# A two-block transformer kernel: expert weights fetched and tokens routed inside the last projection, and one reordering of the cross queries

## The chip, the cores and the metric

The kernel runs on one core of one Trainium2 chip. The metric is the device time in microseconds, the median of several runs. A core has a matrix engine (PE; its weight loads are a row of their own, PEld), a vector engine (DVE), an activation engine (ACT), a general engine (POOL), a queue engine that only issues transfers here (SP), and 16 DMA engines. Each engine works through its own list of instructions in order and waits at semaphores for the others.

## The reference

Two blocks in a row, in 32-bit floating point, on 1024 rows (tokens) of 1024. The second block ends in cross attention and a mixture of experts, which are what the change touches:

```python
    q = _rmsnorm((u @ w_q).reshape(b, s, CROSS_HEADS, CROSS_DIM), qn)
    sc = jnp.einsum('bshd,bmhd->bhsm', q, k).astype(jnp.float32) * (CROSS_DIM ** -0.5)
    pr = jax.nn.softmax(sc, axis=-1).astype(v.dtype)
    o = jnp.einsum('bhsm,bmhd->bshd', pr, v).reshape(b, s, d)
    return o @ w_out
...
    xf = _rmsnorm(h, norm_g).reshape(t, d)
    p_group = jax.nn.softmax(xr @ w_group.astype(f32) + b_group.astype(f32), axis=-1)
    g_sel = jnp.argmax(p_group, axis=-1)
    e_logits = (xr @ w_expert.astype(f32) + b_expert.astype(f32)).reshape(t, N_GROUPS, EXPERTS_PER_GROUP)
    top_p, top_i = lax.top_k(jax.nn.softmax(e_logits, axis=-1), TOP_K)
...
        hid = jax.nn.silu(xb @ w_gate[e]) * (xb @ w_up[e])
        return hid @ w_down[e]
```

There are 4 groups of 8 experts, each token takes one group and two experts in it, and each expert has three matrices of 2 MB.

## The kernel before

The 1024 rows are 8 tiles of 128. A 32-bit product is made of three passes: rows and weights are each cut into a high part (by ACT, a copy to the short format) and a low part (by DVE, the difference), and PE adds high x high, high x low and low x high in one bank of PSUM (`mm3`). A column block is 512 wide, so one row tile against 1024 x 512 weights is 24 products.

**Cross attention** (`pe_cross`, `act_cross`, `dve_cross`). `pe_q(t, n, a, b)` makes the queries of tile t and heads 2n, 2n + 1 in bank n, in eight steps a to b along the contraction. Tile 0 has both halves made first; the second half's last four steps need weight halves that ACT and DVE cut (`act_cw`, `dve_cw`) after the last tiles of the projection ahead. ACT sums the squares of each head (`act_q`), DVE normalises into CQ (`dve_q_norm`, which also frees the bank), PE turns the heads, ACT copies the turned heads to CQT, and `pe_scores` multiplies them with the keys. Between these steps of tile t PE makes pieces of the queries of tile t + 1. The semaphore `cq_mm` counts finished query halves, `cq_ok` normalised ones.

**Last projection** (`project("co2", ...)`). It runs over two column halves; in the second it takes tiles 0 to 2 by half contraction (kh = 0, then kh = 1) and tiles 3 to 7 one after the other. DVE adds each finished tile to the residual rows XRES (`co2_ev`). After each tile a callback of each engine follows: ACT the sum of squares and root, DVE the normalised row into U, SP the two writes of the tile to HBM (`sp_rows_out`: XRES to the output, U to the scratch tensor `xz`, from which the experts gather). PE turns U (`turn_tile`, L192), ACT copies it to RT (L4000), and PE multiplies it with the 36 columns of router weights (`logits`).

**Router** (`dve_route`, `dve_choose`, `pe_route`). After the last product (`co2_mm[32]`) DVE chooses in two calls, tiles 0 to 5 and tiles 6 and 7: maximum and index of the group, mask, two maxima and indices over 32 experts, each as a chain of small operations, each waiting for the one ahead. PE counts the members ahead of each token with products by triangles and ones, DVE builds one-hot matrices (PH, RBV), 16 products of PE (L4420) sort the token numbers into slots, and the last DVE step writes the index of rows for each expert (`idx_ok`). POOL then gathers (L4139) the 128 rows of an expert from `xz`.

**Experts** (`sp_fetch`, `pe_experts`, `act_experts`, `dve_experts`, `pool_experts`). Each expert has six weight pieces of 1 MB. A ring of NR = 8 pieces is filled by SP, in order; piece i waits until piece i - 8 was cut by DVE, and piece 8 also for the first gather. Pieces are cut by ACT (L4124) and DVE (L4129) into four places each, and PE takes 24 products for each of the three matrices. `sp_fetch_first` starts the ring after `co2_mm[32]`: pieces 0 to 3, the rows of tile 7, pieces 4 and 5; pieces 6 and 7 when the last rows have landed.

Of the kernel before, what the change touches and what calls it, by code (L numbers as in the profile page):

```python
# [23 lines left out]
NBLK = 47  # L24
# [87 lines left out]
def program(nc, X, out, cst, scr):  # L112
    ctx = ExitStack()
    with ctx:
# [1283 lines left out]
        def project(tag, x_mm, wd, src, scale_of, areas, first_load, pe_ready, act_ready, dve_ready, dve_evac, evac_done,  # L1398
                    dve_after, act_after, pe_after, order=range(8), third_first=False, begun=None, stands=None, low_in_place=False, lead=None, pe_amid=None):
# [55 lines left out]
            def pe_project():  # L1455
# [5 lines left out]
                for k_, (n, t, kh) in enumerate(steps):  # L1461
# [2304 lines left out]
        def pe_cross():  # L3766
# [152 lines left out]
        BR = bc(2)[:, 0:36]  # L3919
# [49 lines left out]

        def turn_tile(t):  # L3970
            P.wait_ge(*ue_ok[t + 1])
            for hf in range(2):
                P.wait_ge(*rt_ok[2 * (t - 1) + hf + 1 if t else 0])
                for c in range(4):
                    ins = tr(PS[:, hf, 128 * c:128 * c + 128], U[:, t, 512 * hf + 128 * c:512 * hf + 128 * c + 128])
                ins.then_inc(rt_tr.up(), 1)

        def logits_at(t):

            return PS[:, 2 if t < 4 else 3 if t < 6 else 4, 128 * (t % 4):128 * (t % 4) + 36]  # L3980

        def logits(t):
            P.wait_ge(*wr_in[2])
            if t >= 6:
                P.wait_ge(*co2_ev[13])
            P.wait_ge(*rt_ok[2 * t + 1])
            mm(logits_at(t), [(RT[:, k, :], WRT[:, k, :]) for k in range(4)], stop=False)
            P.wait_ge(*rt_ok[2 * t + 2])
            mm(logits_at(t), [(RT[:, k, :], WRT[:, k, :]) for k in range(4, 8)], start=False).then_inc(lg_mm.up(), 1)
# [12 lines left out]
        def co_act_after(t):  # L4002
            A.wait_ge(*co2_ev[row_done(t)])
            act_rms(t, ue_sq, ue_ms, ue_std)
            if t >= 2:
                act_turn_tile(t - 2)

        def co_dve_after(t):
            s_ = ss8[:, t:t + 1]
            V.wait_ge(*ue_sq[t + 1])  # L4010
            dve.tensor_scalar(s_, s_, 1.0 / 1024, EPS2, ALU.mult, ALU.add).then_inc(ue_ms.up(), 1)
# [26 lines left out]
        turn_tile(7)
        act_turn_tile(7)
        logits(7)  # L4040
        close(cq_mm, cq_tr, cs_mm, cp_tr, co_mm, cq_sq, cqt_ok, cp_ok, cq_ok, cb_ok, cr_ok, cpt_ok, co_ok)
        close(*ckv_in, *cq_in)

        W9 = slot(10)
        MH, ML, MR, MX, MTH, MTL = layout(("MH", 2 * SL, F32R), ("ML", 2 * SL, F32R), ("MR", 3 * SL, F32),
                                          ("MX", SL, F32R), ("MTH", 512, F32R), ("MTL", 512, F32R))  # L4050
        MTH, MTL = MTH[:, :], MTL[:, :]
        XB = [bc(0), bc(1)]
        OB = [slot(0)[:, 1024 * i:1024 * i + 1024] for i in range(4)]
        assert CONSTS["ident"][0] == 0
        HID = CT[:, 128:640]
        weg, weu, wed = X["w_e_gate_2"][0], X["w_e_up_2"][0], X["w_e_down_2"][0]
        MXH = [MX[:, 2048 * i:2048 * i + 1024].rearrange("p (c n) -> p c n", c=8) for i in range(2)]
        MXL = [MX[:, 2048 * i + 1024:2048 * i + 2048].rearrange("p (c n) -> p c n", c=8) for i in range(2)]
        IDX = st("idx", NBLK).bitcast(I32)
        GS = st("gs", NBLK)  # L4060
        OVI = st("ovi", NOVF).bitcast(I32)
        NOV = st("nov", 1).bitcast(I32)
# [33 lines left out]

        def raw(i):
            k = i % NR
            return MR[:, 2048 * k:2048 * k + 2048] if k < 6 else slot(1)[:, 2048 * (k - 6):2048 * (k - 6) + 2048]

        def cut_at(x, i):
            return x[:, 2048 * (i % NH):2048 * (i % NH) + 2048]

        def sp_fetch(e, i):
# [6 lines left out]
            else:  # L4113
# [3 lines left out]
            sp.dma_start(raw(i).rearrange("p (k n) -> p k n", k=k // 128),  # L4117
                         src[k * hf:k * hf + k, :].rearrange("(p k) n -> p k n", p=128)).then_inc(e.w_in[i % NR].up(), 16)

        def act_wcut(e, i):  # L4120
            if i < len(e.order):
                A.wait_ge(*e.w_in[i % NR][i // NR + 1])
                A.wait_ge(*e.used[max(i - NH + 1, 0)])
                act.copy(cut_at(MH, i), raw(i)).then_inc(e.w_hi.up(), 1)  # L4124

        def dve_wcut(e, i):
            if i < len(e.order):
                V.wait_ge(*e.w_hi[i + 1])
                dve.tensor_tensor(cut_at(ML, i), raw(i), cut_at(MH, i).bitcast(F32), ALU.subtract).then_inc(e.w_lo.up(), 1)  # L4129
# [192 lines left out]
        main = Experts("e_", [8 * (j % 4) + j // 4 for j in range(32)], 4)  # L4322

        def sp_fetch_first():
            S.wait_ge(*co2_mm[32])
            for i in range(4):
                sp_fetch(main, i)
            sp_rows_out(7)
            for i in range(4, 6):
                sp_fetch(main, i)  # L4330
            S.wait_ge(*res_out[8])
            S.wait_ge(*ue_ok[8])

        sp_fetch_first()
# [7 lines left out]
        wat = [1024]  # L4342

        def wk_(n):
            a = wat[0]
            wat[0] += n
            assert wat[0] <= 4096
            return W9[:, a:a + n]

        def bt(ap, n):  # L4350
            return ap.unsqueeze(2).to_broadcast([128, ap.shape[1], n])

        def rows8(n):
            return wk_(8 * n).rearrange("p (t n) -> p t n", t=8)

        def halfs(ap, k):
            return ap.bitcast(BF16).rearrange("p (k n) -> p k n", k=k)

        io = C("io")
        thr = C("thr")  # L4360
        BX = [128, 16, 32]
        ge_in, ge_ok, dd_in, dd_ok = by_dve("ge_in"), by_act("ge_ok"), by_dve("dd_in"), by_act("dd_ok")
        mem_of, mem_mm, ph_ok, idx_mm, idx_ok = (
            by_dve("mem_of"), by_pe("mem_mm"), by_dve("ph_ok"), by_pe("idx_mm"), by_dve("idx_ok"))
        gt_ok, gr_of, gs_mm, gs_ok = by_dve("gt_ok"), by_pool("gr_of"), by_pe("gs_mm"), by_dve("gs_ok")
# [313 lines left out]
```

## Time and profile before

| | us |
|---|---|
| median of the runs | 2763.07 |
| lowest and highest of 3 runs | 2759.34, 2765.76 |
| span of the profiled execution | 2763.2 |
| PE busy in it | 2647.0 (96%) |
| DVE busy | 1850.2 (67%) |
| ACT busy | 1342.0 (49%) |
| POOL busy | 348.2 (13%) |
| moved by DMA | 451.25 MB |

Times in the rows further down are microseconds from the start of the span. Busy shares are averages over stages with different limits: the experts' stage takes the last 600 us, the part from the first cross query to its begin some 300. An idle time in brackets stands behind the instruction that it precedes, with what ended it.

### The profile page before, as it was taken

How to read it: one execution, taken by the hardware profiler on the slowest of the kernel's cores; microseconds unless marked ns; L12 is line 12 of the kernel's file. 1: busy time of each engine (PE TensorE's matmuls, PEld its weight loads, DVE VectorE, ACT ScalarE, POOL GpSimd, SP SyncE). 2: the span in 40 equal slices, each digit the busy share in tenths (PEclk: the TensorE clock that was granted, in tenths of full speed). 3: DMA queues.
4: the chain of work that ended last, by engine and by line, in shares of the span. 5: the costliest groups of instructions: out<-in, count | busy, mean ns of one | idle time of the engine just before them, and what ended most of it. 6: DMA issues, size and time to landing. Idle time of an engine off the chain costs nothing.

```text
span 2763.2 us, 33234 instructions
## 1 busy us (share of the span) xinstructions
PE 2647.0 (96%) x13274; PEld 2111.2 (76%) x13274; DVE 1850.2 (67%) x2413; ACT 1342.0 (49%) x1919; POOL 348.2 (13%) x222
## 2 busy tenths in 40 slices
PE   7999899998999999999999999999999799999998
PEld 3577666777888888876888877778888688877877
DVE  5777565478776777794453247443344899999998
ACT  3531777434222333354453356344433577777775
POOL 1000460000000000000000000000000265333333
PEclk9999999999999999999999999999999899999999
DMA  8311210023444966623001130210024899999996
GB/s 329 122 62 46 104 47 1 31 98 116 157 152 145 339 210 243 220 104 121 1 31 46 47 122 1 92 61 1 1 71 163 334 367 387 386 378 386 380 378 249
DMA packets 149362, 451.25 MB, mean 163 GB/s; under 512 B 16762, under 2 KB 50840, under 8 KB 124624
## 3 DMA queue, kind: packets, MB, share of 16 engines
q1 hardware_dynamic: 132944, 419.33, 41.2%
q0 software_dynamic: 16256, 29.71, 2.9%
q8 instruction: 107, 1.75, 0.3%
q14 instruction: 55, 0.45, 0.0%
HBM read 411.21 MB, written 62.93 MB: 172 GB/s over the span
## 4 chain that ended last, share of the span: by engine, by line
PE 69%; DMA 12%; DVE 10%; ACT 6%; issue 2%; POOL 1%; SPq 0%; POOLq 0%; DVEq 0%; ACTq 0%
PE PS L181 63%; PE PS L192 5%; DMA MR<-in_w_e_up 4%; DMA MR<-in_w_e_gate 3%; DMA MR<-in_w_e_down 3%; DVE ML L4129 2%; ACT MH L4124 1%; PE PS L643 1%; DMA BC<-xz,ST 1%; DVE BIG L503 0%; ACT BIG L1104 0%; DVE ST L509 0%; DVE WOP L1999 0%; DMA BIG<-in_w_ada 0%; DMA BC<-in_w_ada 0%
## 5 line engine op out<-in xcount | busy, mean ns | idle before, releaser
L4129 DVE TENSOR_TENSOR ML<-MR,MH 128x2048 fp32r<-128x2048 f32 x144 | 329.7, 2302 | 27.3 <-ACT MH L4124 26.4
L181 PE MATMUL PS<-MH,MX 128*128 128x512 f32 x1024 | 322.6, 396 | 11.2 <-DVE ML L4129 8.9
L4124 ACT CAST MH<-MR 128x2048 fp32r<-128x2048 f32 x144 | 275.3, 1914 | 90.5 <-DMA MR<-in_w_e_up 41.9
L181 PE MATMUL PS<-BIG 128*64 128x128 f32 (+12 forms) x1616 | 245.1, 350 | 16.7 <-DVE BIG L4451 4.9
L181 PEld LDWEIGHTS PS<-MH,MX 128*128 128x128 f32 x1024 | 189.9, 189 | 56.5 <-DVE ML L4129 16.6
L181 PEld LDWEIGHTS PS<-BIG 128*64 128x64 f32 (+5 forms) x1616 | 145.1, 165 | 78.2 <-issue 51.9
L181 PE MATMUL PS<-ML,MX 128*128 128x512 f32 x512 | 200.5, 392 | 0.0
L181 PE MATMUL PS<-WOP,T4R 128*128 128x512 f32 x672 | 155.0, 389 | 1.4 <-DVE WOP L2266 1.4
L181 PE MATMUL PS<-T1R,T2R 128*128 128x512 f32 x672 | 154.6, 389 | 0.0
L192 PE MATMUL PS<-CT,BIG 128*128 128x128 f32 (+3 forms) x1016 | 138.4, 275 | 15.1 <-ACT BIG L1332 5.1
L192 PEld LDWEIGHTS PS<-CT,BIG 128*128 128x128 f32 (+3 forms) x1016 | 116.7, 139 | 45.4 <-issue 14.3
L181 PEld LDWEIGHTS PS<-WOP,T4R 128*128 128x128 f32 x672 | 126.0, 188 | 27.9 <-DVE WOP L2266 1.8
L181 PEld LDWEIGHTS PS<-T1R,T2R 128*128 128x128 f32 x672 | 126.2, 188 | 26.2
L4153 POOL DMA_INDIRECT out<-XR,ST x32 | 99.2, 3100 | 268.9 <-DVE XR L4258 268.0
L4129 DVE TENSOR_TENSOR ML<-XR,MH 128x2048 fp32r<-128x2048 f32 x48 | 110.0, 2294 | 9.3 <-ACT MH L4124 9.1
L181 PEld LDWEIGHTS PS<-ML,MX 128*128 128x128 f32 x512 | 96.7, 189 | 20.9
L4124 ACT CAST MH<-XR 128x2048 fp32r<-128x2048 f32 x48 | 91.9, 1914 | 30.6 <-DMA XR<-in_w_e_up 16.2
L181 PE MATMUL PS<-MH,MTH 128*128 128x512 f32 x256 | 102.9, 402 | 1.7 <-DVE MTL L4289 1.7
L181 PE MATMUL PS<-ML,MTH 128*128 128x512 f32 x256 | 100.5, 392 | 0.0
L181 PE MATMUL PS<-MH,MTL 128*128 128x512 f32 x256 | 99.7, 390 | 0.0
L1994 ACT CAST WOP<-BIG 128x1024 fp32r<-128x1024 f32 x40 | 42.1, 1053 | 72.3 <-PE PS L181 62.7
L1999 DVE TENSOR_TENSOR WOP<-BIG,WOP 128x1024 fp32r<-128x1024 f32 x40 | 48.8, 1220 | 40.3 <-ACT WOP L1994 40.3
(645 smaller groups left out, 6026.9 us busy)
## 6 DMA issues: line engine op xcount, KB each, us to landing
MR<-in_w_e_gate SPq DMA_DIRECT2D x50, 1024.0 KB, 19.4
MR<-in_w_e_up SPq DMA_DIRECT2D x48, 1024.0 KB, 18.9
MR<-in_w_e_down SPq DMA_DIRECT2D x46, 1024.0 KB, 19.4
BIG<-in_w_ff SPq DMA_DIRECT2D x32, 1024.0 KB, 7.3
BIG<-fz SPq DMA_DIRECT2D x28, 1024.0 KB, 5.0
fz<-BIG SPq DMA_DIRECT2D x48, 512.0 KB, 2.7
XR<-in_w_e_down SPq DMA_DIRECT2D x18, 1024.0 KB
BC<-in_w_ada SPq DMA_DIRECT2D x32, 512.0 KB, 3.5
```

The lines of the kernel that those rows point to most:

```text
L181: ins = pe.matmul(o, l, r, start=(start and n == 0), stop=(stop and n == len(pairs) - 1), skip_group_check=True)
L192: return pe.transpose(o, i, C("ident")[0:k, 0:k])
L643: ins = pe.matmul(PS[:, t % 4, 0:416], XT[:, k, 128 * t:128 * t + 128], LW[0][:, k, :], start=k == 0, stop=k == 7, skip_group_check=True)
L1994: act.copy(w1_buf(n)[:, 0:1024], w1_src(n)).then_inc(w1_hi.up(), 1)
L1999: dve.tensor_tensor(w1_buf(n)[:, 1024:2048], w1_src(n), w1_buf(n)[:, 0:1024].bitcast(F32), ALU.subtract).then_inc(w1_lo.up(), 1)
L4124: act.copy(cut_at(MH, i), raw(i)).then_inc(e.w_hi.up(), 1)
L4129: dve.tensor_tensor(cut_at(ML, i), raw(i), cut_at(MH, i).bitcast(F32), ALU.subtract).then_inc(e.w_lo.up(), 1)
L4153: gps.indirect_dma_start(out[0], rows_of(e, j), OB[j % NO], None, bounds_check=1023, oob_is_err=False).then_inc(e.o_out[j % NO].up(), 16)
```

## The change

It has four parts.

1. Expert pieces 0 to 3 are fetched inside the last projection: pieces 0 and 1 once the projection's last two weight pieces are cut, pieces 2 and 3 after product 24 (tile 3), whose rows they overwrite. Their places, and with them the whole ring, are laid out anew (`RING`, `HALVES`, `raw`): four of the eight places are interleaved halves in which a partition's 8 KB are four runs of 2 KB. After the last product follow pieces 4 and 5, then tile 7's rows, then 6 and 7 under the same waits as before.
2. The router works on the raw residual rows: the norm's gain is multiplied into the router weights once (`wr_ok`), the row's scale into the logits. So `turn_tile` waits only for `co2_ev`, and it and `logits` come earlier in the projection, also after a tile's first half contraction (`pe_half`). The mean square's scale and addend go into ACT's root, one DVE step less.
3. Tiles 0 to 3 are chosen (`dve_choose_group`, `dve_choose_two`), counted and ranked (`dve_rank`) in DVE's callbacks of tiles 4, 5 and 6; PE's first member products stand behind tile 6 and eight slot products behind the last turn. Tiles 4 to 7 follow after the last product in one call each.
4. In `pe_cross` all of `pe_q(1, 0)` stands ahead of the last four steps of `pe_q(0, 1)`.

```diff
@@ project
+                if sp_after is not None:
+                    sp_after(w_ok)
...
+                    elif n == 1 and pe_half is not None and t >= 3:
+                        pe_half(t)
@@ pe_cross
             pe_q(0, 0)
-            pe_q(0, 1)
+            pe_q(0, 1, 0, 4)
...
                     if t == 0 and n == 1:
-                        pe_q(1, 0, 0, 4)
+                        pe_q(1, 0)
+                        pe_q(0, 1, 4, 8)
                     P.wait_ge(*cq_ok[2 * t + n + 1])
...
-                elif t < 7:
-                    pe_q(t + 1, 0, 0 if t else 4, 8)
+                elif 0 < t < 7:
+                    pe_q(t + 1, 0)
@@ callbacks of the last projection
         def turn_tile(t):
-            P.wait_ge(*ue_ok[t + 1])
+            P.wait_ge(*co2_ev[row_done(t)])
...
+        def co_pe_half(t):
+            if t == 3:
+                logits(1)
+            turn_tile(t - 1)
 
         def co_pe_after(t):
+            if t == 2:
+                logits(0)
+            if 1 <= t <= 2:
+                turn_tile(t - 1)
             if t >= 3:
-                logits(t - 3)
-            if t >= 2:
-                turn_tile(t - 2)
+                logits(t - 1)
+            if t == 6:
+                pe_members_first()
...
+            if t == 5:
+                dve_choose_two(0, 4)
+            if t == 6:
+                dve_rank(0, 4)
+            dve_router_row(t)
+            if t == 3:
+                dve_route_tables()
+            if t == 4:
+                dve_choose_group(0, 4)
@@ ring
+        RING = (4, 5, 0, 1, 2, 3, 6, 7)
+        HALVES = area[1][:, 4 * SL:6 * SL].rearrange("p (c h n) -> p h c n", c=8, h=2)
...
+            k = RING[i % NR]
+            if k < 4:
+                return HALVES[:, k // 2, 4 * (k % 2):4 * (k % 2) + 4, :]
+            return quads(slot(8 if k < 6 else 1)[:, 2048 * (k % 2):2048 * (k % 2) + 2048])
...
+        def co_sp_after(w_ok):
+            for i in range(2):
+                S.wait_ge(*w_ok[3 + i])
+                sp_fetch(main, i)
...
         for t in range(7):
             sp_rows_out(t)
+            if t == 2:
+                S.wait_ge(*co2_mm[24])
+                for i in range(2, 4):
+                    sp_fetch(main, i)
...
         def sp_fetch_first():
             S.wait_ge(*co2_mm[32])
-            for i in range(4):
+            for i in range(4, 6):
                 sp_fetch(main, i)
             sp_rows_out(7)
-            for i in range(4, 6):
-                sp_fetch(main, i)
             S.wait_ge(*res_out[8])
             S.wait_ge(*ue_ok[8])
+            S.wait_ge(*rt_tr[16])
```

**PE in the cross stage**, before: the end of tile 0's queries. L192 are four turns of CQ; products with CXH and CXL as stationary operands are query steps; those with BC are the scores.

```order
L181 MATMUL PS<-CWL,CXH 128x512
L192 MATMUL PS<-CT,BIG 128x128 x4
L181 MATMUL PS<-CXH 128x512
L181 MATMUL PS<-CXH,CXL 128x512
L181 MATMUL PS<-CWL,CXH 128x512
```

Behind tile 0's second set of turns stood twelve products of tile 1's queries, and only then the scores. Now, at the second set:

```order
L181 MATMUL PS<-CXL,CXH 128x512
L181 MATMUL PS<-CXL 128x512
L181 MATMUL PS<-CWL,CXH 128x512
L192 MATMUL PS<-CT,BIG 128x128 x4
L181 MATMUL PS<-BC,BIG 128x256 x8
```

The turns now stand directly behind the last step of the half that they turn, and the scores directly behind the turns.

**PE behind the last product of the last projection**, before. Rows with 36 columns are router products, L192 turns, wide rows from 256 down the counts of members, L4420 the slots.

```order
L181 MATMUL PS<-RWL,RXH 128x512
L181 MATMUL PS<-BC 128x36 x8
L192 MATMUL PS<-CT,BIG 128x128 x8
L181 MATMUL PS<-BC 128x36 x8
L192 MATMUL PS<-CT,BIG 128x128 x8
L181 MATMUL PS<-BC 128x36 x8
L192 MATMUL PS<-CT,BIG 128x128 x8
L181 MATMUL PS<-BC 128x36 x8
L181 MATMUL PS<-BIG 128x256
```

And now (L4215 are the slot products):

```order
L181 MATMUL PS<-RWL,RXH 128x512
L181 MATMUL PS<-BC 128x36 x8
L192 MATMUL PS<-CT,XR 128x128 x8
L4215 MATMUL PS<-CT,BC 128x64 x8
L181 MATMUL PS<-BC 128x36 x8
L181 MATMUL PS<-BC 128x128
L181 MATMUL PS<-BC 128x96
L181 MATMUL PS<-BC 128x64
L181 MATMUL PS<-BC 128x32 x9
L4215 MATMUL PS<-CT,BC 128x64 x8
```

Two turns and two sets of router products have moved ahead of the last product, and so have the wide counts of members and half of the slot products' inputs.

**SP around the last product**, before (the last product is awaited ahead of the first weight piece):

```order
L4022 DMA out<-XR 128x1024
L4024 DMA xz<-BIG 128x1024
L4117 DMA MR<-in_w_e_gate 128x2048 x2
L4117 DMA MR<-in_w_e_up 128x2048 x2
L4022 DMA out<-XR 128x1024
L4024 DMA xz<-BIG 128x1024
L4117 DMA MR<-in_w_e_gate 128x2048 x2
L4117 DMA XR<-in_w_e_up 128x2048 x2
L4117 DMA MR<-in_w_e_down 128x2048 x2
```

And now (pieces 0 to 3 have gone to places ahead of tile 0's and of tile 3's rows):

```order
L4054 DMA out<-XR 128x1024
L4056 DMA xz<-BIG 128x1024
L4118 DMA BIG<-in_w_e_gate 128x4x512 x2
L4054 DMA out<-XR 128x1024
L4056 DMA xz<-BIG 128x1024
L4118 DMA XR<-in_w_e_up 128x2048 x2
L4118 DMA BIG<-in_w_e_down 128x2048 x2
L4118 DMA BIG<-in_w_e_gate 128x4x512 x2
```

Four pieces are gone from here, tile 7's rows stand behind two pieces instead of four, and pieces in interleaved places read 128x4x512.

## Rows read from the trace of the kernel before

**Rows 1.** The page, chain that ended last: shares of the span by engine.
```profile
PE 69%; DMA 12%; DVE 10%; ACT 6%; issue 2%; POOL 1%; SPq 0%; POOLq 0%; DVEq 0%; ACTq 0%
```

**Rows 2.** The chain in order of time: start us, us, what.
```profile
2115.52 0.90 PE PS L192 x8
2116.42 7.20 PE PS L181 x40
...
2153.30 5.55 DMA BC<-xz,ST
...
2369.95 19.48 DMA MR<-in_w_e_gate
```

**Rows 3.** Timeline of PE, 2130 to 2163: start us, us, instruction, [idle ahead <-releaser].
```profile
2132.88 1.98 PE L181 MATMUL PS<-BC 128*128 128x36 f32 x16 [0.25 <-ACT BC L4000]
...
2162.32 1.19 PE L181 MATMUL PS<-MH,MX 128*128 128x512 f32 x2 [1.45 <-issue]
```

**Rows 4.** Windows: us; PE, PEld, DVE, ACT, POOL busy; clock, DMA share, GB/s.
```profile
12.00:56.00 44.00, 41.61 (x155) 17.92 (x156) 30.04 (x71) 17.23 (x34) 2.18 (x5) 0.96 1.05 389
2020.00:2023.50 3.50, 3.50 (x19) 3.31 (x18) 2.60 (x4) 2.26 (x4) 0.00 (x0) 0.61 0.84 269
2133.00:2152.00 19.00, 10.16 (x96) 9.08 (x96) 16.56 (x55) 9.47 (x11) 0.00 (x0) 0.78 0.99 396
2360.00:2715.00 355.00, 346.45 (x1612) 285.47 (x1611) 328.31 (x229) 254.19 (x191) 121.97 (x56) 1.00 1.00 382
```

**Rows 5.** Timeline of PE in the cross stage, tile 0.
```profile
1864.02 0.79 PE L181 MATMUL PS<-CXL,CXH 128*128 128x512 f32 x1 [5.24 <-DVE CWL L3650]
...
1868.32 0.60 PE L192 MATMUL PS<-CT,BIG 128*128 128x128 f32 x4
...
1871.53 0.60 PE L192 MATMUL PS<-CT,BIG 128*128 128x128 f32 x4
...
1874.74 3.61 PE L181 MATMUL PS<-BC,BIG 128*128 128x256 f32 x16
```

**Rows 6.** Timeline of DVE there: the normalising of tile 0's two halves.
```profile
1864.51 0.69 DVE L3860 TENSOR_TENSOR BIG<-PS,ST 128x512 f32<-128x512 f32 x1
...
1870.18 0.69 DVE L3860 TENSOR_TENSOR BIG<-PS,ST 128x512 f32<-128x512 f32 x1
```

**Rows 7.** Timeline of ACT there: squares of the second half, copies to CQT.
```profile
1868.52 0.38 ACT L3808 ACTIVATE CSN<-PS 128x256 f32<-128x256 f32 x1 [3.30 <-PE PS L181]
...
1871.95 1.27 ACT L3835 ACTIVATE BIG<-PS,ST 128x512 f32<-128x512 f32 x2 [2.00 <-PE PS L192]
```

**Rows 8.** Timeline of DVE in the router, 2132 to 2153.
```profile
2132.59 1.29 DVE L4016 SCALAR_TENSOR_TENSOR BIG<-XR,ST,BC 128x1024 f32<-128x1024 f32 x1
...
2134.90 0.51 DVE L4438 TENSOR_TENSOR BIG<-PS,BC 128x72 f32<-128x72 f32 x3 [0.40 <-PE PS L181]
...
2136.91 0.35 DVE L4400 TENSOR_REDUCE BIG<-BIG 128x6 f32<-128x192 f32 x1
...
2142.99 0.22 DVE L4400 TENSOR_REDUCE BIG<-BIG 128x2 f32<-128x64 f32 x1
...
2145.96 0.18 DVE L4462 TENSOR_TENSOR BIG<-BIG 128x32 f32<-128x32 f32 x1
...
2148.72 2.36 DVE L4475 TENSOR_TENSOR BC<-CT,BIG 128x1024 bf16<-128x1024 f32 x2
...
2152.24 0.18 DVE L4483 TENSOR_SCALAR ST<-BIG 128x32 int32<-128x32 f32 x1
```

**Rows 9.** The DMA view: packets in 12 to 56 us; one issue, us to landing.
```profile
DMA packets 8166, 17.13 MB, mean 389 GB/s; under 512 B 565, under 2 KB 1727, under 8 KB 8164
...
BC<-in_norm_ffn POOLq DMA_DIRECT2D x1, 512.0 KB, 4.6
```

**Rows 10.** Timeline of SP: issues of expert pieces 0 and 1, and of 8 and 9.
```profile
2130.06 0.81 SPq L4117 DMA_DIRECT2D MR<-in_w_e_gate  x2
...
2158.87 0.80 SPq L4117 DMA_DIRECT2D MR<-in_w_e_down  x2
```

More of the change, by code:

```diff
@@ new lines, in program, with step, gstep @@
+        GT = bc(3)[:, 768:784]
+        GTR = bc(3)[:, 784:800]
+        GTP = [bc(3)[:, 800 + 8 * i:808 + 8 * i].bitcast(BF16) for i in range(3)]
+        PH2 = PH
+        SC_ = [bc(3)[:, 832 + 48 * i:880 + 48 * i] for i in range(2)]
+        os_, qq, cq, blk, rkm = bc(3)[:, 928:960], wk_(16), wk_(16), wk_(16), wk_(16)
+        RB2 = halfs(bc(3)[:, 0:600], 16)
+        def step():
+            V.wait_ge(*vs.last)
+            return dve
+        def gstep():
+            G.wait_ge(*gs.last)
+            return gps
@@ new lines, in members, with pe_members_first, pe_slots @@
+        def members(s_, n):
+            return MMB[:, 32 * s_:32 * s_ + 32].unsqueeze(1).to_broadcast([128, n, 32])
+        def pe_members_first():
+            P.wait_ge(*mem_of[1])
+            pre = PS[:, 3, 0:256].rearrange("p (t n) -> p t n", t=8)
+            mm(PS[:, 3, 0:256], [(SUB, MMB)])
+            for s_ in range(4):
+                ins = mm(pre[:, s_ + 1:8, :], [(ONEB, members(s_, 7 - s_))], start=False)
+            ins.then_inc(mem_mm.up(), 1)
+        def pe_slots(a, b):
+            for k in range(2):
+                P.wait_ge(*ph_ok[a // 2 + k + 1])
+                for t in range(a, b):
+                    ins = pe.matmul(PS[:, 2, 0:64], PH[:, 8 * k + t, :], RBV[:, 8 * k + t, :], start=(a + k + t == 0),
+                                    stop=(k == 1 and t == 7), skip_group_check=True)
+            return ins
@@ new lines, in dve_choose_two @@
+        def dve_choose_two(a, b):
+            tl = slice(a, b)
+            _, em, _, e32, first, second = chosen(a, b)
+            dve_first_max(em, 32, m1[:, tl], i1[:, tl], e32)
+            dve_one_hot(first, i1[:, tl], 32, ALU.is_equal)
+            step().scalar_tensor_tensor(out=em, in0=first, scalar=NEG, in1=em, op0=ALU.mult, op1=ALU.add).then_inc(vs.up(), 1)
+            dve_first_max(em, 32, m2[:, tl], i2[:, tl], e32)
+            dve_one_hot(second, i2[:, tl], 32, ALU.is_equal)
+            step().tensor_tensor(MMB.rearrange("p (t n) -> p t n", t=8)[:, tl, :], first, second,
+                                 ALU.add).then_inc(mem_of.up(), 1)
@@ new lines, in program @@
+        turn_tile(7)
+        act_turn_tile(7)
+        pe_slots_first()
+        logits(7)
+        MH, ML, MR, MX, MTH, MTL = layout(("MH", 2 * SL, F32R), ("ML", 2 * SL, F32R), ("MR", 3 * SL, F32),
+                                          ("MX", SL, F32R), ("MTH", 512, F32R), ("MTL", 512, F32R))
+        MTH, MTL = MTH[:, :], MTL[:, :]
+        XB = [bc(0), bc(1)]
+        OB = [slot(0)[:, 1024 * i:1024 * i + 1024] for i in range(4)]
+        assert CONSTS["ident"][0] == 0
+        HID = CT[:, 128:640]
@@ L4120, in act_wcut, with cut_at @@
+        MXH = [MX[:, 2048 * i:2048 * i + 1024].rearrange("p (c n) -> p c n", c=8) for i in range(2)]
+        MXL = [MX[:, 2048 * i + 1024:2048 * i + 2048].rearrange("p (c n) -> p c n", c=8) for i in range(2)]
+        NOV = st("nov", 1).bitcast(I32)
+        def cut_at(x, i):
+            return x[:, 2048 * (i % NH):2048 * (i % NH) + 2048]
         def act_wcut(e, i):
@@ L4338, in program @@
             sp_fetch(main, i)
[L4342 to L4360, printed above, removed]
@@ L4424, in act_route @@
+            mm(PS[:, 3, 128:256], [(SUB, MMB[:, 128:256])], start=False)
+            for s_ in range(4, 7):
+                ins = mm(pre[:, s_ + 1:8, :], [(ONEB, members(s_, 7 - s_))], start=False)
+            ins.then_inc(mem_mm.up(), 1)
+            mm(PS[:, 5, 0:32], [(ONEB, MMB[:, 32 * t:32 * t + 32]) for t in range(8)]).then_inc(mem_mm.up(), 1)
+            pe_slots(4, 8).then_inc(idx_mm.up(), 1)
         def act_route():
```

307 lines of the change are left out of this document (148 added, 159 removed).

## The prediction

> **What bounds the kernel now.** I read the page first: matrix work is 69% of the chain that ended last, transfers 12%, DVE 10% [rows 1]. The chain in order of time says where each rules. Up to 2130.06 TensorE leads with no gap: one row tile of the last projection is 0.90 us of turning and 7.20 us of 24 products and 16 router products [rows 2]. From 2130.06, when the last product is done, to 2162.32 the router leads: DVE chooses experts, then the first gather comes (2153.30, 5.55 us) and TensorE starts on the first expert at 2162.32 [rows 2, 3]. From there PE, DVE and ACT lead until 2369.95, and from then on the weight transfers [rows 2]. That last stretch is full: 382 GB/s at a DMA share of 1.00, and TensorE is nearly as busy, 346 of 355 us [rows 4]. So the end moves with whatever moves the entry into the expert stage, and with the rate of the weights.
>
> **Cross queries, the reordering.** Tile 0's second half of queries waits for weight halves: PE resumes at 1864.02 after 5.24 us idle [rows 5]. The change puts tile 1's first-half queries into that hole. But they use bank 0, which is free only when DVE has normalised tile 0's first half: that operation starts at 1864.51, lasts 0.69 and ends at 1865.20 [rows 6], and DVE and ACT get there by an order that the change leaves alone. The turning of that half is queued ahead of them as well and needs the same operation. So PE resumes 1.2 us later than before, at 1865.2. Then: 4 turns and 24 products. Before, PE did these and 12 more products in 1864.02 to 1874.74, 10.7 us, without idle [rows 5], the first ones at half clock; the work is the same, so it would end at 1865.2 + 10.7 less one turn of 0.4 = 1875.4. Now tile 0's second half is the last product, and nothing covers its tail. Before, its sum of squares began at 1868.52 and its normalised rows were ready at 1870.18 + 0.69 = 1870.87 [rows 6, 7], that is 2.4 us from the end of the products; they were hidden behind half of tile 1's queries. Now PE waits 2.5 us, turns for 0.4 us, and waits again for the two copies of the turned queries, which ACT begins 0.4 us after the turn began and does in 1.27 us [rows 5, 7]; before, these too were covered by 12 products. Scores then start at 1875.4 + 2.5 + 0.4 + 1.3 = 1879.6 to 1879.8, against 1874.74: **+5.0 us**, and from there PE is the chain, so it stays. New is also a weakly used stretch of 4.4 us. At 2016 to 2020 PE was idle for some 3 us, and the granted clock then averaged 0.61 over the 3.5 us that followed [rows 4], a mix of the levels of 1.2 and 2.4 GHz; those 3.5 us do what 2.1 do at the upper level, so it cost 1.4. Here it costs between 0 and 1.4; I take **+0.7**.
>
> **Router amid the projection.** Tiles are turned one and a half steps earlier because the raw rows no longer wait for the norm. Before, five turns and four sets of router products lay inside the projection; now seven and six, plus five products that count members. A turn is 0.90; 16 router products are 7.20 less 24 products of 0.229 = 1.7 [rows 2]; the five count 960 columns, 0.4 to 0.5 us. That is 2 x (0.90 + 1.7) + 0.5 = **+5.7 us** before the last product. No wait joins them, by my sum: each PE step takes 8.2 us, and DVE needs in it 0.7 (adding a tile), 1.5 (norm, 1.29 of it in one operation [rows 8]) and at most 3.9 (choosing), or 2.5 plus 1.2 us of waiting (ranking); the first choice is ready some 5 us before PE asks. The row tiles written out and the four early weight pieces run beside this on a DMA with room to spare; nothing there waits for them, and SP is only delayed on rows that are needed much later.
>
> **After the last product** (times from that point; before it was 2130.06). Before: DVE starts choosing at 4.8 (2134.90, behind the logits of tile 5) and has all members at 15.9 (2145.96) [rows 8]. Two calls cost 11.1 us: an operation on 192 columns takes 0.39 start to start (0.35 busy), on 64 columns 0.26 [rows 8], and each call has 18 or 20 of them. Now DVE waits for tile 7's logits. PE does logits 6 (to 1.7), turn 7 (2.6), 8 ready slot products (3.2) and logits 7; a set took 1.98 at 2132.88 [rows 3], so it ends at 5.1. One call on four tiles follows: 13 operations on 128 columns at 0.32 by interpolation, two on 144 at 0.35, five small at 0.21: 5.9 us, so 11.1, which is 4.8 earlier. Then from 2145.96 to the index at 2152.42, 6.4 us, of which 2.36 are two operations on 1024 columns [rows 8] and 2.5 four on 512. With half the columns in each the saving is a little under half of 4.9, 2.2, and four instead of eight slot products remain behind the last DVE step, 0.2. Together **-7.2 us**. The first gather then finds the queue almost empty. Its 5.55 us [rows 2] fell beside two weight pieces; a plain quiet load of 512 KB on the same queue took 4.6 [rows 9], so -0.9 to 0; I take **-0.4**. DVE's two cuts (4.5) and gate steps (1.9) still fit in ahead of the gathered rows, with 1 us of room.
>
> **The pieces fetched early.** Ahead of the change, pieces 0 to 3 are issued at 2130.06, and piece 8 only at 2158.87, when the ring of eight is full and the first gather has landed [rows 10]. These two conditions stay. So the early pieces let the queue run dry sooner, and then it waits for the same event: at the issue of piece 8, 184 pieces are ahead in both kernels. The early fetch is worth **0** on the path. It would be worth 4 x 1.05 MB / 382 GB/s = 11.0 us if the stream never stopped.
>
> **Smaller packets.** Half of the ring now lies in interleaved halves, so each piece there is 512 packets of 2 KB, not 128 of 8 KB. At the start of the kernel 2 KB pieces ran at 389 GB/s (8166 packets for 17.13 MB) [rows 4, 9], while the 8 KB pieces at 2133 to 2152 had 396. That is 1.8% on 92 pieces of 2.7 us, 4.5 us at most; but the expert stage itself, mixed with gathers, has 382 [rows 4], below both, so perhaps nothing. Range 0 to 4.5, I take **+0.5**. ACT and DVE read the interleaved halves in runs of 512 instead of one of 2048: I take nothing for that, as the number of columns is the same. The Trainium skill, DMA: Bandwidth & Descriptors, section Why small descriptors are slow (HBM only), puts a fixed cost of about 3 cycles on each packet, beside 32 bytes moved in a cycle. By that rule 2 KB would be about 3.5% dearer than 8 KB, an estimate from that page: 9 us over 92 pieces; the trace's 389 against 382 agrees with it only if something else than the engines' beats limits the stage.
>
> **Sum.** +5.0 + 0.7 + 5.7 - 7.2 - 0.4 + 0.5 = +4.3 us on a span of 2763.2, which is 0.1 over the median of the runs: 2767.4.
>
> **Rivals.** (a) The stream keeps its head start: if TensorE can catch up and only transfers count, the end is moved by +5.7 + 5.7 - 11.0 + 0.5 = +0.9: 2764. For it: the last 390 us are transfers. Against it: the wait for the gather ahead of piece 8. (b) The cross stall is filled after all: the 5.24 idle us vanish instead of 5.7 being added, 2767.4 - 5.7 - 5.2 = 2756.5, faster. It needs bank 0 free by 1858.8; the row says 1865.20. (c) Slower: 2 KB packets bind the stage. Engine time per byte was (1.05 / 389) / (0.99 / 396) = 1.08 of that of 8 KB packets [rows 4]; if this time is the limit, 92 x 2.7 x 8% = 20 us is added, 2787, and half of it gives 2777. It decides as soon as packets, not memory, fill the share of 1.00. (d) Slower: DVE's new steps in the projection come late and PE waits for members at tile 6; it decides when they use up the 5 us of room, and a gap the size of one choice, 4 us, gives 2771.6.
>
> **Chances.** The forecast has 0.58, and with the bounds of its terms spans 2763.5 to 2771.5. (a) 0.10, (b) 0.09, (c) 0.12, (d) 0.08, something else that is faster 0.03. A measurement of this kernel tells about 0.2% (5.5 us) from no change. Faster: (b) and 0.03, 0.12. Same: 0.38 of the forecast and (a), 0.48. Slower: 0.20 of the forecast, (c) and (d), 0.40. The range 2758 to 2777 leaves out 0.12 below and 0.06 above.
>
> **What would show it.** In the profile after: PE idle up to about 1865.2, then two new gaps of 2.5 and 1.3 us before the scores; the last projection's product 10 to 12 us later than 2130; from there to the first gather 16 us, not 23.2; a quiet DMA ahead of it; the issue of piece 8 right behind the gather; and 382 GB/s or more in the expert stage. I am wrong if the scores start before 1875, if the DMA keeps busy between the last product and the gather, or if the rate of the stage changes by over 1%.

## The result, and the profile after

The changed kernel takes 2784.35 us (median of 4 runs, 2781.53 to 2785.59), beside 2764.32 for the kernel before (4 runs): a ratio of 1.0076, with a 95% interval of 1.0064 to 1.0089. It is 20 us slower, and lies outside the range of the forecast, 2767.4 (2758 to 2777). The profiled execution has a span of 2781.6 us.

Single executions of the same code reach the cross stage at different times, 1853.7 to 1858.9 in the traces of this case. I therefore measure stages from one point, the start of the long idle time that PE has amid tile 0's queries (in the kernel before it stands ahead of the last four query steps, in the changed one ahead of the first turns: 1864.02 - 5.24 = 1858.78 before [rows 5], 1862.29 - 6.53 = 1855.76 after).

| us | before | after | moved | forecast |
|---|---|---|---|---|
| that point to the start of the scores | 15.96 | 22.01 | +6.05 | +5.7 |
| scores to the last product | 255.12 | 262.84 | +7.7 | +5.7 |
| last product to the first expert product | 32.46 | 24.83 | -7.6 | -7.6 |
| first expert product to the end | 600.9 | 616.2 | +15.3 | +0.5 |
| sum | 904.4 | 925.8 | +21.4 | +4.3 |

The last product counts here as the start of the PE record that follows it, and each column is one trace. In the forecast, +5.0 and +0.7 stand in the first line, and -7.2 and -0.4 in the third. The cross stage, timeline of PE after (start us, us, instruction, [idle ahead <-releaser]), for [rows 5]:

```profile
1862.29 1.09 PE L192 MATMUL PS<-CT,BIG 128*128 128x128 f32 x4 [6.53 <-DVE BIG L3869]
...
1875.97 0.66 PE L192 MATMUL PS<-CT,BIG 128*128 128x128 f32 x4 [2.44 <-DVE BIG L3869]
1877.77 5.37 PE L181 MATMUL PS<-BC,BIG 128*128 128x256 f32 x16 [1.14 <-ACT BIG L3844]
```

DVE and ACT there, for [rows 6] and [rows 7]:

```profile
1861.45 0.69 DVE L3869 TENSOR_TENSOR BIG<-PS,ST 128x512 f32<-128x512 f32 x1
...
1875.22 0.69 DVE L3869 TENSOR_TENSOR BIG<-PS,ST 128x512 f32<-128x512 f32 x1
```

```profile
1873.56 0.38 ACT L3817 ACTIVATE CSN<-PS 128x256 f32<-128x256 f32 x1 [11.41 <-PE PS L181]
...
1876.45 1.27 ACT L3844 ACTIVATE BIG<-PS,ST 128x512 f32<-128x512 f32 x2 [1.46 <-PE PS L192]
```

The three gaps are the ones that were forecast: 6.53 us until DVE's normalising, then 2.44 and 1.14 us. In the last row, the same 16 score products took 3.61 us before [rows 5] and take 5.37 now.

From the last product to the first expert, PE, DVE and SP after, for [rows 3], [rows 8] and [rows 10]:

```profile
2140.61 1.87 PE L181 MATMUL PS<-BC 128*128 128x36 f32 x16
2142.31 1.07 PE L192 MATMUL PS<-CT,XR 128*128 128x128 f32 x8
2143.22 0.40 PE L4215 MATMUL PS<-CT,BC 128*128 128x64 bf16 x8
2143.62 1.98 PE L181 MATMUL PS<-BC 128*128 128x36 f32 x16
2151.59 0.66 PE L181 MATMUL PS<-BC 128*128 128x128 bf16 x12 [6.00 <-DVE BC L4253]
...
2162.01 1.98 PE L192 MATMUL PS<-CT,BC 128*128 128x128 f32 x8 [7.14 <-DMA BC<-xz,ST]
2165.44 1.19 PE L181 MATMUL PS<-MH,MX 128*128 128x512 f32 x2 [1.45 <-issue]
```

```profile
2145.63 0.31 DVE L4235 TENSOR_TENSOR CSN<-PS,ST 128x144 f32<-128x144 f32 x1 [1.11 <-PE PS L181]
...
2151.24 0.29 DVE L4253 TENSOR_TENSOR BC<-CT 128x128 bf16<-128x128 f32 x1
...
2155.36 0.18 DVE L4301 TENSOR_SCALAR ST<-CSN 128x32 int32<-128x32 f32 x1
```

```profile
2140.80 1.22 SPq L4118 DMA_DIRECT2D BIG<-in_w_e_gate  x2
...
2150.93 0.81 SPq L4118 DMA_DIRECT2D XR<-in_w_e_up  x2
2161.98 0.80 SPq L4118 DMA_DIRECT2D BIG<-in_w_e_down  x2
```

One call of DVE begins 5.0 us behind the last product (forecast 5.1) and the index is ready at 14.9, where it was 22.6; the first gather is issued at 15.8. The queue is not quiet ahead of it, as pieces 6 and 7 (`XR<-in_w_e_up x2`) go out at 2150.93, 5.5 us before the gather.

Windows of after (us; PE, PEld, DVE, ACT, POOL busy; clock, DMA share, GB/s), for [rows 4]:

```profile
1864.00:1872.00 8.00, 8.00 (x29) 6.42 (x28) 0.00 (x0) 0.00 (x0) 0.00 (x0) 0.78 0.01 2
1877.00:1884.00 7.00, 6.24 (x21) 5.20 (x22) 1.86 (x4) 3.04 (x8) 0.00 (x0) 0.76 0.00 1
2133.00:2152.00 19.00, 13.00 (x102) 11.66 (x102) 11.85 (x35) 11.96 (x16) 0.00 (x0) 0.88 0.64 224
2360.00:2715.00 355.00, 337.12 (x1554) 275.00 (x1553) 316.38 (x228) 245.84 (x185) 125.45 (x55) 1.00 0.96 370
2400.00:2700.00 300.00, 283.11 (x1303) 230.26 (x1302) 267.61 (x189) 208.53 (x155) 105.51 (x46) 1.00 0.96 369
```

The last stage runs at 370 GB/s, where it had 382 [rows 4]. The page's chain by engine, for [rows 1], and the chain in order of time, for [rows 2]:

```profile
PE 65%; DVE 14%; DMA 12%; ACT 5%; issue 3%; SPq 0%; POOL 0%; POOLq 0%; DVEq 0%; ACTq 0%
```

```profile
2121.22 7.33 PE PS L181 x40
2129.42 7.71 PE PS L181 x45
...
2156.42 5.55 DMA BC<-xz,ST
...
2573.17 23.70 DMA BIG<-in_w_e_up
...
2618.03 17.18 DMA XR<-in_w_e_up
```

The piece of 2573.17 went to an interleaved place and took 23.7 us from its issue to its landing, the one of 2618.03 to a contiguous place and took 17.2; both times hold the wait in the queue. (The name BIG stands for both kinds of places, XR for contiguous ones alone.) And the page's count of packets, after:

```profile
DMA packets 186226, 451.25 MB, mean 162 GB/s; under 512 B 16762, under 2 KB 50840, under 8 KB 173776
```

It was 149362 before: 36864 more, that is 384 for each of 96 pieces, with the same bytes.

### The profile page after: what moved, and what is told of

The parts are those of the page before. It is cut to its first block, busy times and chain, and to the rows that moved or that the text cites. A ratio compares the mean times of both kernels' runs of the same rounds, so it can differ in the third digit from the quotient of the medians.

```text
span 2781.6 us, 33233 instructions
## 1 busy us (share of the span) xinstructions
PE 2653.0 (95%) x13275; PEld 2113.3 (76%) x13275; DVE 1847.9 (66%) x2413; ACT 1343.4 (48%) x1919; POOL 354.5 (13%) x222
## 4 chain that ended last, share of the span: by engine, by line
PE 65%; DVE 14%; DMA 12%; ACT 5%; issue 3%; SPq 0%; POOL 0%; POOLq 0%; DVEq 0%; ACTq 0%
PE PS L181 60%; DVE ML L4350 5%; DMA BIG<-in_w_e_up 5%; PE PS L192 5%; DMA BIG<-in_w_e_gate 2%; DMA XR<-in_w_e_up 2%; DMA BIG<-in_w_e_down 1%; ACT MH L4345 1%; DVE XR L4479 1%; PE PS L643 1%; DVE BIG L503 0%; ACT BIG L1104 0%; DVE ST L509 0%; DMA BIG<-in_w_ada 0%; DVE WOP L2003 0%
## 5 line engine op out<-in xcount | busy, mean ns | idle before, releaser
L4350 DVE TENSOR_TENSOR ML<-BIG,MH 128x2048 fp32r<-128x2048 f32 x144 | 328.2, 2298 | 42.8 <-ACT MH L4345 42.5
L4345 ACT CAST MH<-BIG 128x2048 fp32r<-128x2048 f32 x144 | 275.2, 1913 | 120.7 <-DMA BIG<-in_w_e_up 60.5
L181 PE MATMUL PS<-BIG 128*64 128x128 f32 (+11 forms) x1600 | 242.7, 350 | 10.9 <-ACT BIG L3443 4.3
L181 PEld LDWEIGHTS PS<-BIG 128*64 128x64 f32 (+4 forms) x1600 | 143.4, 165 | 72.1 <-issue 51.6
L192 PE MATMUL PS<-CT,BIG 128*128 128x128 f32 (+3 forms) x952 | 130.9, 277 | 24.8 <-DVE BIG L3869 9.0
L192 PEld LDWEIGHTS PS<-CT,BIG 128*128 128x128 f32 (+3 forms) x952 | 110.0, 139 | 55.5 <-issue 21.4
L4374 POOL DMA_INDIRECT out<-XR,ST x32 | 85.1, 2659 | 278.8 <-DVE XR L4479 277.6
L4345 ACT CAST MH<-XR 128x2048 fp32r<-128x2048 f32 x48 | 91.9, 1914 | 23.4 <-DMA XR<-in_w_e_up 12.2
L4360 POOL DMA_INDIRECT BC<-xz,ST x32 | 63.8, 1992 | 191.7 <-DVE ST L4301 123.4
```

The lines of the kernel that those rows point to most:

```text
L181: ins = pe.matmul(o, l, r, start=(start and n == 0), stop=(stop and n == len(pairs) - 1), skip_group_check=True)
L192: return pe.transpose(o, i, C("ident")[0:k, 0:k])
L4345: act.copy(quads(cut_at(MH, i)), raw(i)).then_inc(e.w_hi.up(), 1)
L4350: dve.tensor_tensor(quads(cut_at(ML, i)), raw(i), quads(cut_at(MH, i).bitcast(F32)), ALU.subtract).then_inc(e.w_lo.up(), 1)
L4360: gps.indirect_dma_start(XB[j % 2], None, XZ, rows_of(e, j), bounds_check=1023, oob_is_err=False).then_inc(e.x_in[j % 2].up(), 16)
L4374: gps.indirect_dma_start(out[0], rows_of(e, j), OB[j % NO], None, bounds_check=1023, oob_is_err=False).then_inc(e.o_out[j % NO].up(), 16)
```

## The experiments

**Which part costs what.** The kernel before took 2763.7 (median of 12) beside these runs. First the changed kernel with a ring of contiguous places; pieces 2 and 3 then can't go early.

```diff
-                return HALVES[:, k // 2, 4 * (k % 2):4 * (k % 2) + 4, :]
+                return quads(area[1][:, 4 * SL + 2048 * k:4 * SL + 2048 * k + 2048])
...
-            if t == 2:
-                S.wait_ge(*co2_mm[24])
-                for i in range(2, 4):
-                    sp_fetch(main, i)
...
-            for i in range(4, 6):
+            for i in range(2, 6):
```

> The changed kernel with the ring laid out contiguously again, so that all 192 expert pieces move in 8 KB packets; for that, pieces 2 and 3 are fetched after the last product instead of amid the projection (pieces 0 and 1 stay early). Theory P (the 2 KB packets slow the expert stage): some 15 us faster than the changed kernel, near 2769, and the stage's rate back from 370 to above 380 GB/s. Rival L (the stage suffers from something else: the early fetches, the later entry): no gain, near 2784, with the same 370 GB/s. The late pieces 2 and 3 cost nothing by either.

Measured: 2771.57, ratio 1.0027 (1.0017 to 1.0038), so 12.8 us faster than the changed kernel. The stage has 380 GB/s again. Pieces 2 and 3, which now come late, were not free, though I had expected it: from the last product to the first expert product it takes 27.6 us, where the changed kernel takes 24.8. By this, and by its last stage, which is 14.1 us shorter (602.0 against 616.2), the packets cost some 14 to 16 us.

The converse: the kernel before with half, then (with `k >= 0` in place of the condition) with all of its ring places interleaved. Not shown is that the transfer and both cuts are written in four runs for this.

```diff
...
+            if 2 <= k < 6:
+                pair = (MR, slot(1))[k // 6][:, 4096 * (k // 2 % 3):4096 * (k // 2 % 3) + 4096]
+                return pair.rearrange("p (c h n) -> p h c n", c=4, h=2)[:, k % 2, :, :]
...
```

> The kernel before with nothing changed but the layout of ring places 2 to 5: pairs of places are interleaved in runs of 2 KB, so half of the pieces move in 2 KB packets, all else in 8 KB. Theory P1 (a price for each packet): +15 us, near 2779. Theory P2 (pieces of unequal packets in one queue come out of order and starve the in-order consumers): +15 us as well, with 2 KB pieces landing later than 8 KB pieces issued beside them. Rival L: 2764.

> The kernel before with all eight places in interleaved pairs: every piece moves in 2 KB packets. Theory P1 (a price for each packet): twice the loss of the half, about +30 us, near 2794. Theory P2 (only unequal packets hurt): the loss is gone, near 2764 to 2767. Rival L: 2764.

Measured: 2777.69, ratio 1.0046 (1.0030 to 1.0063), and 2790.45, ratio 1.0095 (1.0078 to 1.0112): +14.0 and +26.8 us, twice as much for twice as many small pieces. So the loss needs no unequal pieces in one ring. The same window of before and of the run with all places interleaved:

```profile
2400.00:2700.00 300.00, 291.54 (x1353) 239.67 (x1352) 277.25 (x194) 215.11 (x161) 104.78 (x48) 1.00 1.00 381
```

```profile
2400.00:2700.00 300.00, 276.92 (x1274) 224.73 (x1273) 259.75 (x182) 201.11 (x150) 100.41 (x45) 1.00 1.00 358
```

The queue is as full and moves 6% less. With half of the places interleaved it is not as full. The DMA view over the same 300 us, in 40 slices of 7.5 us (tenths of the busy share), with half and with all:

```profile
DMA  9999799999989989998998999799899989969999
DMA  9999999999999999999999999999999999999999
```

With half, the share falls below 0.9 in 9 of the slices and averages 0.96 at 367 GB/s, and in the changed kernel it is the same, 0.96 at 369. In these two, the busy time for a byte is no higher than before (0.96 / 369 against 1.00 / 381); the engines pause instead. Their loss fits the count of packets, but how it comes about there was not shown.

The cuts read interleaved places as fast as others, by the groups of this window (out<-in xcount | busy, mean ns | idle ahead), before and with all interleaved:

```profile
L4129 DVE TENSOR_TENSOR ML<-MR,MH 128x2048 fp32r<-128x2048 f32 x72 | 164.7, 2288 | 16.7 <-ACT MH L4124 16.1
...
L4124 ACT CAST MH<-MR 128x2048 fp32r<-128x2048 f32 x72 | 137.8, 1913 | 62.4 <-DMA MR<-in_w_e_up 36.9 <-DMA MR<-in_w_e_down 13.1 <-DMA MR<-in_w_e_gate 11.2
```

```profile
L4135 DVE TENSOR_TENSOR ML<-MR,MH 128x2048 fp32r<-128x2048 f32 x67 | 152.3, 2288 | 27.0 <-ACT MH L4130 26.7
L4130 ACT CAST MH<-MR 128x2048 fp32r<-128x2048 f32 x66 | 126.2, 1912 | 73.9 <-DMA MR<-in_w_e_up 44.1 <-DMA MR<-in_w_e_gate 17.6 <-DMA MR<-in_w_e_down 12.2
```

Then the changed kernel with the old order of the cross queries, and (later) the kernel before with the new order alone:

```diff
...
-                        pe_q(1, 0)
-                        pe_q(0, 1, 4, 8)
+                        pe_q(1, 0, 0, 4)
...
```

> The changed kernel with the old order of the cross queries alone. My sum (+5.0 and a clock term of 0 to 1.4): 5 to 6.4 us faster than the changed kernel, near 2778, PE idle before the scores down from three gaps to one of 5.2 us. Rival (the reordering fills the stall and the loss is all in the expert stage): no gain or up to 5 us slower than the changed kernel, 2784 to 2789.

> The kernel before with the new order of the cross queries and nothing else. By the trace of the changed kernel the scores start 6.05 us later from the start of the idle time, and the scores and what follows lose 1.6 us more at the lower clock: +7.0 to +7.7 us, 2771. The prediction's sum (+5.0 and +0.7) would give 2769.4. Rival (the order only loses together with the new router, alone the transfers at the end hide it): 2764. Rival (b) of the prediction, the 5.24 idle us are filled: 2758.

Measured: 2777.34, ratio 1.0044 (1.0028 to 1.0061), 7.0 us faster than the changed kernel; and 1.0031 (1.0019 to 1.0043) for the new order alone, +8.6 us (5.2 to 11.9) on 2762. In its trace the point above to the last product takes 8.0 us longer than before, and the scores run slowly here too:

```profile
1876.08 5.41 PE L181 MATMUL PS<-BC,BIG 128*128 128x256 f32 x16 [1.14 <-ACT BIG L3840]
```

So the order costs 7 to 9 us wherever it stands, and nothing at the end hides it.

**What a small packet costs.** The kernel before with 4 KB runs in all places (the first lines, against the run with all places interleaved), and with its own contiguous places but the source read in another order of rows (the second; its experts then multiply rows with the wrong weights, at the same work):

```diff
...
-                return pair.rearrange("p (c h n) -> p h c n", c=4, h=2)[:, k % 2, :, :]
+                return pair.rearrange("p (c h n) -> p h c n", c=2, h=2)[:, k % 2, :, :]
```

```diff
-                         src[k * hf:k * hf + k, :].rearrange("(p k) n -> p k n", p=128))
+                         src[k * hf:k * hf + k, :].rearrange("(k p) n -> p k n", p=128))
```

> The kernel before with all eight ring places interleaved in runs of 1024, so packets of 4 KB: 128 packets more for each of 192 pieces, where 2 KB had 384 more. Theory (a fixed time per packet, 5.8 ns): a third of +26.8, so +8.9 us, 2772.6, and 373 GB/s in 2400 to 2700. Rival 1 (interleaving itself costs, whatever the run): +27, 2790, 358 GB/s. Rival 2 (a threshold between 2 and 4 KB): 2764, 381 GB/s.

> The kernel before with its ring places untouched and contiguous, but each piece's rows dealt to the partitions in another order, so that the source is read in runs of 2 KB (the sums over the contraction then pair wrong rows: the work is the same, the result is not). ACT and DVE read what they read before. Theory (a price per packet in the transfer): as with all places interleaved, +26.8 us, 2790.5, 358 GB/s. Rival 1 (the interleaved target in SBUF costs, by bank or by the engines that read it): 2764, 381 GB/s. Rival 2 (reads from HBM in larger leaps cost more on top): over 2795.

Measured: ratio 1.0024 (1.0015 to 1.0034), +6.7 us; and 1.0080 (1.0066 to 1.0095), +23.3. In the second my expectation overlooked that a row of a down matrix is twice as long, so those 64 pieces went in 4 KB runs: it had 57344 packets more, not 73728. The table sets the last stage (first expert product to the end, one trace each) against the packets:

| kernel | packets more | last stage, us | more than before | per 1000 packets |
|---|---|---|---|---|
| before | 0 | 600.9 | | |
| 4 KB in all places | 24576 | 609.3 | +8.4 | 0.34 |
| 2 KB in half of them | 36864 | 615.6 | +14.7 | 0.40 |
| the change | 36864 | 616.2 | +15.3 | 0.42 |
| the change, old cross order | 36864 | 617.4 | +16.5 | 0.45 |
| 2 and 4 KB in the source alone | 57344 | 626.0 | +25.1 | 0.44 |
| 2 KB in all places | 73728 | 629.7 | +28.9 | 0.39 |

With the target in SBUF contiguous each packet costs about as much (0.44), so it is the packets, not the layout. Spread over 16 DMA engines, 0.34 to 0.45 us per 1000 is an estimate of 5 to 7 ns of an engine for each packet, 6.3 with 2 KB in all places.

**What the rest is worth.** The changed kernel with a contiguous ring and the old cross order is left with its router and pieces 0 and 1 early:

> The changed kernel with contiguous ring places (packets of 8 KB; pieces 2 and 3 after the last product) and the old order of the cross queries. Theory (two separate losses, and a router that is a wash): the two gains measured one by one add up, 2784.4 - 12.8 - 7.0 = 2764.6, a ratio of 0.999 to 1.002 to the kernel before; the last expert stage 380 GB/s. Rival 1 (the losses overlap, since transfers rule the end and PE has slack there): only the larger counts in full, 2768 to 2772. Rival 2 (router amid the projection is a gain that the losses covered): under 2759.

Measured: 2765.25, ratio 1.0004 (0.9995 to 1.0013). The two gains add up (forecast 2764.6), and what is left is not told from the kernel before.

Then nothing early, in two orders: tile 7's rows behind six pieces, and (with pieces 4 and 5 moved behind them) behind four, as in the kernel before. The lines are against the run just shown.

```diff
-                          lead=(co_pe_lead, co_act_lead, co_dve_lead), sp_after=co_sp_after, pe_half=co_pe_half)
+                          lead=(co_pe_lead, co_act_lead, co_dve_lead), pe_half=co_pe_half)
...
-            for i in range(2, 6):
+            for i in range(6):
                 sp_fetch(main, i)
             sp_rows_out(7)
```

> As the run before it, but pieces 0 and 1 too are fetched only after the last product, so nothing is fetched early. Theory (head start is lost at the wait for the first gather ahead of piece 8): within 1 us of the run before it, issue of piece 8 at the same time. Rival (a) of the prediction, the stream keeps its head start: two pieces of 2.75 us later, +5.5 us. Rival, the early pieces disturb the projection: 1 to 2 us faster.

> 8 KB packets, old cross order, the changed router, and no piece early, but this time with tile 7's rows behind four pieces (0 to 3) and pieces 4 and 5 after them, as in the kernel before. Theory (the 4.6 us of e6 were the rows of tile 7 landing late behind six pieces, not the missing head start): the write to the scratch tensor lands 16 us after the last product instead of 21.9, the first gather is issued 17 us after it instead of 22.8, and the time is that of e5, 2765 (2763.5 to 2766.5). Rival (a) of the prediction (a head start of two pieces is worth 5.5 us): 2770, as e6.

Measured: 1.0022 (1.0013 to 1.0031) and 1.0020 (1.0011 to 1.0029), so both some 4 to 5 us behind the run with two early pieces. My theory failed twice: early pieces are worth something. The chains in order of time say why; first with six pieces ahead of the rows, then with four:

```profile
2138.26 18.11 DMA xz<-BIG
...
2157.28 6.67 DMA BC<-xz,ST
```

```profile
2137.18 12.29 DMA xz<-BIG
...
2150.38 10.06 DMA BC<-xz,ST
```

Since the index is ready 15 us behind the last product and no longer 22, the write of tile 7's rows is what the gather waits for, and the gather then shares the queue with pieces: 6.7 and 10.1 us, against 5.55 in the changed kernel. Last, with pieces 0 and 1 early again, the rows behind only two pieces (the lines up to the dots), and the same without piece 8's wait for the gather (the lines behind them):

```diff
-            for i in range(2, 6):
+            for i in range(2, 4):
                 sp_fetch(main, i)
             sp_rows_out(7)
+            for i in range(4, 6):
+                sp_fetch(main, i)
...
-            if i == NR:
-                S.wait_ge(*main.x_in[0][1])
```

> As e5 (8 KB packets, old cross order, changed router, pieces 0 and 1 early), but tile 7's rows go out behind two pieces (2 and 3) and pieces 4 and 5 after them. Theory (in e5 the gather waited 1.5 us for these rows and took 7.3 instead of 5.6 us): first gather issued 15.6 us after the last product, first expert product 24.7 us after it instead of 27.9; -2 to -3 us, 2762.5, a ratio of 0.999 to the kernel before. Rival (transfers from piece 8 on set the end, and they only move by what the gather's landing moves): the same -2 to -3. Rival (pieces 4 and 5 come later and PE waits for them): 2765 or more.

> As e11, and piece 8 no longer waits for the first gather, only for the cut of piece 0 (done 2147.9 in e11's trace; piece 8 went at 2154.22 there). In 2150 to 2155 the queue of e11 ran at 213 GB/s, so it filled half of these 5 us. Theory T (TensorE's entry decides, since it is nearly as busy as the transfers): the gather meets pieces 8 and 9, the entry comes 0 to 2.5 us later, and the time with it: 2762 to 2764.5 against 2761.9 of e11. Rival S (the stream decides, it ends when its bytes are through): the missing 2.5 to 3 us of transfer are made good, 2759 to 2759.5, a ratio of 0.999 or less to the kernel before.

Measured: 2761.91, ratio 1.0005 (0.9996 to 1.0014), and 2765.25, ratio 1.0008 (0.9999 to 1.0017). Neither is told from the kernel before, so no version here beats it. The gain of 2 to 3 us that I expected from rows behind two pieces is not seen in the ratio either (1.0005, where rows behind four had 1.0004). The traces tell more than the times:

| 8 KB packets | last product to first gather's issue, us | gather | to first expert product | first expert product to the end |
|---|---|---|---|---|
| before | 23.4 | 5.55 | 32.5 | 600.9 |
| new router, none early, rows behind 6 | 23.0 | 6.67 | 33.1 | 600.7 |
| none early, rows behind 4 | 17.1 | 10.06 | 30.7 | 602.1 |
| two early, rows behind 4 | 17.3 | 7.29 | 28.1 | 603.2 |
| two early, rows behind 2 | 15.8 | 7.56 | 26.8 | 600.7 |
| the same, piece 8 not waiting | 15.8 | 9.78 | 29.1 | 601.5 |
| the change (2 KB), four early | 15.8 | 5.55 | 24.8 | 616.2 |

In the run without piece 8's wait, that piece is issued 17.2 us after the last product, in the row above it 23.4, the window 2150 to 2155 moves 415 GB/s instead of 213, and yet the last stage is no shorter; the gather takes 2.2 us longer. With 8 KB packets it takes 601 to 603 us from TensorE's first expert product, whatever head start the stream has.

## Why the prediction was wrong, step by step

- **Smaller packets: the step that failed.** I took +0.5, with 4.5 as the upper bound, because 389 GB/s with 2 KB packets at the start of the kernel lay above the stage's 382 [rows 4]. The trace gives +15.3 of 21.4 us, and the runs 12.8 to 14.0. The stage ran at 370 instead of 382 GB/s, a sign that the prediction itself named. The mistake was to compare GB/s of two stretches. In the same rows the engines' time for a byte was 8% higher (share 1.05 at 389 against 0.99 at 396), and in the run with all places at 2 KB that came out in kind: at a share of 1.00 the stage ran at 358 against 381, so each byte took 6.4% longer. The transfers lead the chain in the last 393 us [rows 2]; 6.4% of these is 25 us, and half of it 12.6, near the 26.8 and 14.0 measured. Rival (c) was this mechanism, as far as the run with all places shows it (with half, the engines also pause); it had 20 us over all 92 pieces and only 0.12, and with it a range that ended at 2777.
- **The price from a page: too low.** The Trainium skill, DMA: Bandwidth & Descriptors, section Why small descriptors are slow (HBM only), has a fixed cost of about 3 cycles on each packet. The kind of cost agrees with the traces, as the loss grows with the count of packets and not with the layout; my estimate from it, 3.5% and 9 us, is too low against the measured 6.4% and 15.3 us, and the measurement decides.
- **Cross queries, +5.0: right**, gap by gap: PE resumes 6.53 us after the common point (6.4 forecast), waits 2.44 (2.5) and 1.14 (1.3). (Between the first two gaps stand 4 turns and 36 products, not the 24 that the prediction names; its 10.2 us for them hold all 36.)
- **The clock, +0.7 (0 to 1.4): right in kind, too small.** The term was meant for the stretch behind the two new gaps. That one cost 1.8: the scores took 5.37 instead of 3.61 us, at a granted clock of 0.76 in 1877 to 1884, a mix of 1.2 and 2.4 GHz. What the prediction put at nothing is the stretch behind the first gap, which grew from 5.24 to 6.53 us. In both traces the granted clock averages 0.50 (1.2 GHz) from PE's first instruction behind that gap to 1867, but this is 3.0 us before and 4.7 us now, so products and turns up to the second turn took 11.2 us, not 10.2. Together 2.8; with the +5.0 that is the 7.7 to 8.0 us of the traces.
- **Router amid the projection, +5.7: right.** With the old cross order, the same point to the last product takes 277.2 us against 271.1: +6.1, and no wait of PE for members. The rest of the 7.7 in the first table is the clock of the scores.
- **After the last product, -7.6: right as a sum, wrong in what it was owed to.** The router's chain gave it all: the index is ready 7.6 us earlier (14.9 against 22.6), where -7.2 was forecast. The -0.4 for a gather on an almost empty queue did not come: it took 5.55 us as before, beside pieces 6 and 7. And the sum holds only with the early pieces, which the prediction put at 0. Without early pieces the new router saves at most 1.8 us (32.5 to 30.7), with two early 4.4 to 5.6, with all four 7.6. The early fetch did not shorten the gather, it kept it from growing to 6.7 or 10.1.
- **The early pieces as a head start, 0, and rival (a): the stream's lead is worth nothing**, as the run without piece 8's wait showed. Its argument was not quite mine: it holds even when that wait is gone. Why the stage then ends at the same time (the ring of eight lets the stream be no further ahead of the cuts, or TensorE with 346 of 355 us busy can't follow) was not told apart.
- **Rivals (b) and (d)** did not occur.

The balance: cross 8, packets 15, projection 6, less 7.6, makes 21.4. The kernel's own idea, routing early, costs about as much TensorE time ahead of the last product (6.1 us) as it saves behind it (5.6 with two early pieces, 7.6 with four).

## What to carry to other kernels

Where transfers lead and the DMA share is 1.00, count packets before you lay out a buffer: an interleaved place that makes 8 KB runs into 2 KB runs cost 6% of the rate here when all pieces were so, and 3% or some 15 us for half a ring, where four early pieces brought 5.8 (30.7 to 24.8, by the traces). Two stretches' GB/s alone do not tell what a layout costs; try the layout in the stage itself, as even the share per byte showed the loss only when all pieces were small. When a dependent chain gets shorter, look again at every write that it used to cover: here tile 7's rows and the queue ahead of the gather became the wait. And a gap of TensorE is not over when it ends: here the products behind each stretch of idle time ran at the lower clock for a while, and a gap that grew by 1.3 us cost 1.0 more in them.

## What the runs showed of the hardware that was not expected

- By the estimate above, 5 to 7 ns of a DMA engine for each packet beyond 128 in a piece of 1 MB, much the same for interleaved targets and scattered sources (0.39 and 0.44 us per 1000 packets).
- With half of the pieces in 2 KB packets the DMA share falls to 0.96 while the rate falls to 367 to 369 GB/s; with all of them it is 1.00 at 358. Why the mixed stream shows less busy time per byte than the uniform one stays open.
- A granted clock that averages 0.78 in 1864 to 1872 and 0.76 in 1877 to 1884 stands behind gaps of 6.5 and of 2.4 plus 1.1 us; the latter cost 1.8 us on 16 score products.
- The first gather of 512 KB took 5.4 to 10.1 us in these runs, the longer times with more weight pieces issued shortly ahead of it or beside it. How many of their bytes were still in the queue was not measured.
